# Expert weights of a mixture of experts fetched as pairs of tiles instead of single tiles

### Which function is being tuned?

```python
def _moe(tokens, router_w, router_bias, w_gate, w_up, w_down):
    ...
    xb = xpad[row_tok].reshape(n_blocks, MOE_BLOCK, D)

    def expert_block(args):
        xblk, e = args
        h = jax.nn.silu(xblk @ w_gate[e]) * (xblk @ w_up[e])
        return h @ w_down[e]

    yb = lax.map(expert_block, (xb, block_e)).reshape(P, D)
```

### What was edited?

Two rows of a weight matrix that follow each other go to one partition: row 256 j + 2 p + r of the matrix is now in partition p of tile 2 j + r, where it was row 128 k + p in partition p of tile k. Tiles 2 j and 2 j + 1 come in one transfer of 1 MB with 8 KB pieces, so there are six slots of two tiles and six semaphores. The transposes of x and h take every second column, to match. `AHEAD` goes from 3 to 4, so that a pair is never cut; the order becomes gate tiles 4 to 7, up 0 to 7, gate 0 to 3 of the next block, down 0 to 7.

```diff
--- before.py
+++ after.py
@@ -1024,9 +1024,9 @@
                 sp.dma_start(order[:], a["order"].to_broadcast([P, NE + NG + MAX_OVER + 1])).then_inc(in_c, 16)
                 sp.dma_start(below[:], a["below"].rearrange("s p c -> p s c")).then_inc(in_c, 16)
                 weights = expert_weights(a, layer)
-                for c in range(RAW):
-                    sp.dma_start(raw[:, c], weights[c // KT][0, :, c % KT, :]).then_inc(w_in, 16)
-                sp.wait_ge(w_in, 16 * RAW)
+                for c in range(RAW // 2):
+                    sp.dma_start(raw[:, 2 * c:2 * c + 2], weights[c // (KT // 2)][0, :, c % (KT // 2)]).then_inc(w_in, 16)
+                sp.wait_ge(w_in, 8 * RAW)
 
             @block.gpsimd
             def _(pool):
@@ -1146,11 +1146,16 @@
 
 
 RAW, RING = 12, 8
-AHEAD = 3
+AHEAD = 4
 
 
 def expert_weights(a, layer):
-    return [a[n][layer].rearrange("e (k p) n -> e p k n", p=P) for n in ("moe_w_gate", "moe_w_up", "moe_w_down")]
+    return [a[n][layer].rearrange("e (k p r) n -> e p k r n", p=P, r=2) for n in ("moe_w_gate", "moe_w_up", "moe_w_down")]
+
+
+def paired(v, k):
+
+    return v[:, (k // 2) * 2 * P + k % 2:(k // 2 + 1) * 2 * P:2]
 
 
 def phase_experts(nc, a, scr, ident, layer, table, raw):
@@ -1173,7 +1178,7 @@
         xh, xl = sb("xh", [P, KT, P], F32R), sb("xl", [P, KT, P], F32R)
         hh, hl = sb("hh", [P, KT, P], F32R), sb("hl", [P, KT, P], F32R)
         pg, pu, pd, pT = banks("pg", 2), banks("pu", 2), banks("pd", 2), banks("pT", 2)
-        raw_in = [sem(f"raw_in{i}") for i in range(RAW)]
+        raw_in = [sem(f"raw_in{i}") for i in range(RAW // 2)]
         x_in, x_t, x_hi, x_lo = sem("x_in"), sem("x_transposed"), sem("x_hi"), sem("x_lo")
         hi, lo, used = sem("w_hi"), sem("w_lo"), sem("chunk_used")
         sg_ok, h_ok, h_t, h_hi, h_lo = sem("silu_ready"), sem("h_ready"), sem("h_transposed"), sem("h_hi"), sem("h_lo")
@@ -1203,22 +1208,20 @@
                 def load(b, i, experts):
                     which, k, nxt = ORDER[i]
 
-
-                    if k > 0:
-                        first_next = i + 1 < NCH and ORDER[i + 1][1] == 0
-                        sp.wait_ge(lo, b * NCH + place(i) + (2 if first_next else 1))
+                    if (which, k) != (UP, 0):
+                        sp.wait_ge(lo, b * NCH + place(i) + (4 if (which, k) == (GATE, KT - 2) else 2))
                     slot = place(i) % RAW
-                    sp.dma_start(raw[:, slot], weights[which][bass.ds(experts[nxt], 1), :, k, :]
-                                 .rearrange("o p n -> (o p) n")).then_inc(raw_in[slot], 16)
-
-
-                for i in range(RAW - AHEAD, NCH):
+                    sp.dma_start(raw[:, slot:slot + 2], weights[which][bass.ds(experts[nxt], 1), :, k // 2]
+                                 .rearrange("o p r n -> (o p) r n")).then_inc(raw_in[slot // 2], 16)
+
+
+                for i in range(RAW - AHEAD, NCH, 2):
                     load(0, i, (0, 1))
 
                 def body(b):
                     experts = [sp.value_load(table[0:1, bass.ds(b + n, 1)], min_val=0, max_val=NE - 1)
                                for n in range(2)]
-                    for i in range(NCH):
+                    for i in range(0, NCH, 2):
                         load(b, i, experts)
 
                 turns(sp, body, bound, 1)
@@ -1231,7 +1234,7 @@
                 def transpose_x(half):
                     for k in range(4):
                         last = pe.transpose(pT[half][:, k * P:(k + 1) * P],
-                                            xb[:, (4 * half + k) * P:(4 * half + k + 1) * P], ident[:])
+                                            paired(xb, 4 * half + k), ident[:])
                     last.then_inc(x_t, 1)
 
                 def multiply(b, c, out, lhs, k):
@@ -1272,12 +1275,12 @@
                         if i == GATE_END:
                             pe.wait_ge(x_in, b * 16 + 32)
                             transpose_x(0)
-                        if (which, k, nxt) == (GATE, AHEAD - 2, 1):
+                        if (which, k, nxt) == (GATE, AHEAD - 3, 1):
                             for half in range(2):
                                 pe.wait_ge(h_ok, b * 2 + half + 1)
                                 for kk in range(4):
                                     last = pe.transpose(pT[half][:, kk * P:(kk + 1) * P],
-                                                        hs[:, (4 * half + kk) * P:(4 * half + kk + 1) * P], ident[:])
+                                                        paired(hs, 4 * half + kk), ident[:])
                                 last.then_inc(h_t, 1)
                         if (which, k) == (DOWN, 4):
                             transpose_x(1)
@@ -1296,7 +1299,7 @@
                 act.dma_start(xb[:], xs[0]).then_inc(x_in, 16)
 
                 def split_hi(b, c):
-                    act.wait_ge(raw_in[c % RAW], b * (16 * NCH // RAW) + 16 * (c // RAW + 1))
+                    act.wait_ge(raw_in[c % RAW // 2], b * (16 * NCH // RAW) + 16 * (c // RAW + 1))
 
                     act.wait_ge(used, b * NCH + c + 1)
                     act.activation(wh[:, c % RING], raw[:, c % RAW], ACT.Copy).then_inc(hi, 1)
```

### What did one profiled run look like?

How to read it: one execution, slowest core, us unless ns; L and a number is a source line. 1 busy time by engine, 2 the same in 40 slices (tenths; PEclk the granted TensorE clock), 3 DMA queues, 4 the chain that set the end, 5 groups by cost and what they waited for, 6 DMA issues and landing times. The chain is left out here.

```text
span 2235.9 us, 29673 instructions
## 1 busy us (share of the span) xinstructions
PE 1928.3 (86%) x8577; PEld 1528.8 (68%) x8577; DVE 1558.6 (70%) x1845; ACT 1223.2 (55%) x1486; POOL 172.1 (8%) x215
## 2 busy tenths in 40 slices
PE   6699999999697499999999991788399999999992
PEld 1578687777586377777777770567277777777772
DVE  4775757485424488888888886224388888888885
ACT  4223121313311378787888883222288888878783
POOL 0013131232100100000000001000100000000002
PEclk9799999999797699999999995897599999999996
DMA  9365747465622699999999983130699999999994
GB/s 340 125 217 159 244 122 258 145 218 157 236 96 96 231 362 375 375 379 375 380 366 385 365 329 131 48 114 22 234 376 365 382 370 380 375 376 379 376 378 157
DMA packets 194658, 603.53 MB, mean 270 GB/s; under 512 B 21912, under 2 KB 33320, under 8 KB 193981
## 3 DMA queue, kind: packets, MB, share of 16 engines
q1 hardware_dynamic: 170474, 519.66, 62.3%
q10 hardware_dynamic: 13540, 46.16, 5.2%
q0 software_dynamic: 10608, 37.28, 5.1%
HBM read 550.03 MB, written 52.99 MB: 270 GB/s over the span
## 5 line engine op out<-in xcount | busy, mean ns | idle before, releaser
L1362 DVE TENSOR_TENSOR moe_wl<-raw,moe_wh 128x1024 fp32r<-128x1024 f32 x774 | 895.7, 1219 | 151.8 <-ACT moe_wh L1302 147.0
L1302 ACT ACTIVATE moe_wh<-raw 128x1024 fp32r<-128x1024 f32 x774 | 751.4, 1052 | 21.0 <-PE moe_pg L324 20.6
L322 PE MATMUL moe_pg<-moe_wh,moe_xh 128*128 128x512 f32 x524 | 213.7, 408 | 31.9 <-DVE moe_wl L1362 31.9
L322 PE MATMUL moe_pd<-moe_wh,moe_hh 128*128 128x512 f32 x512 | 208.1, 407 | 4.5 <-DVE moe_wl L1362 0.9
L322 PE MATMUL heads_pj<-heads_wh,hTh 128*128 128x512 f32 (+1 forms) x512 | 198.1, 387 | 14.5 <-DVE heads_rt L730 9.2
L323 PE MATMUL moe_pg<-moe_wl,moe_xh 128*128 128x512 f32 x524 | 206.3, 394 | 0.0
L324 PE MATMUL moe_pg<-moe_wh,moe_xl 128*128 128x512 f32 x524 | 206.2, 394 | 0.0
L322 PE MATMUL moe_pu<-moe_wh,moe_xh 128*128 128x512 f32 x512 | 202.5, 395 | 0.0
L324 PE MATMUL moe_pd<-moe_wh,moe_hl 128*128 128x512 f32 x512 | 200.3, 391 | 0.0
L323 PE MATMUL moe_pd<-moe_wl,moe_hh 128*128 128x512 f32 x512 | 200.0, 391 | 0.0
L324 PE MATMUL moe_pu<-moe_wh,moe_xl 128*128 128x512 f32 x512 | 199.6, 390 | 0.0
(11 more groups left out here) (264 smaller groups left out, 2967.8 us busy)
## 6 DMA issues: line engine op xcount, KB each, us to landing
raw<-in_moe_w_gate_dram SPq DMA_DIRECT2D x262, 512.0 KB, 6.2
raw<-in_moe_w_up_dram SPq DMA_DIRECT2D x256, 512.0 KB, 5.8
raw<-in_moe_w_down_dram SPq DMA_DIRECT2D x256, 512.0 KB, 7.4
head_raw<-in_w_mod_dram SPq DMA_DIRECT2D x80, 512.0 KB, 4.5
moe_xb<-xs_scr ACTq DMA_DIRECT2D x36, 512.0 KB, 6.8
ys_scr<-moe_yb ACTq DMA_DIRECT2D x34, 512.0 KB, 7.5
head_raw<-in_ret_w_in_dram SPq DMA_DIRECT2D x32, 512.0 KB, 5.1
xs_scr<-heads_zero POOLq DMA_DIRECT2D x25, 512.0 KB, 7.2
```

What stands on the lines that cost most here:

```text
L322: pe.matmul(out, lhs[0], rhs[0], start=start, stop=False)
L1302: act.activation(wh[:, c % RING], raw[:, c % RAW], ACT.Copy).then_inc(hi, 1)
L1362: dve.tensor_tensor(wl[:, c % RING], raw[:, c % RAW], f(wh[:, c % RING]), ALU.subtract).then_inc(lo, 1)
```

### How fast was the old version?

| what | value |
|---|---|
| median of 3 runs | 2240.03 us (2237.47 to 2240.47) |
| span of the profiled execution | 2235.9 us |
| PE busy | 1928.3 us, 86% of the span |
| DVE busy | 1558.6 us, 70% |
| ACT busy | 1223.2 us, 55% |
| splits on DVE, `moe_wl`, x774 | 895.7 us, 1219 ns each |
| splits on ACT, `moe_wh`, x774 | 751.4 us, 1052 ns each |
| fetches of expert tiles, 512 KB each | x774, median 5.8 to 7.4 us from issue to landing |
| stores of a block's result (`ys_scr<-moe_yb`) | x34 |

### What was predicted before the run?

TensorE was taken to set the pace in the expert stage, busy 96.94 of 100 us. Terms 1.36 - 0.1 - 0.37 = +0.9 us a block, by 32 blocks +28 us; forecast 2266 us, range 2236 to 2290 us.

### What happened to the run time?

Run time went up by 1.5%.

The changed kernel takes 2273.07 us (median of 4 runs, 2271.6 to 2275.91) against 2238.93 us for the kernel before (4 runs, 2237.47 to 2240.47). The ratio is 1.0149, 95% interval 1.0136 to 1.0163: slower by 34.1 us, or 1.5%.

The account below looks back on a forecast made before the run.

Parts of the forecast that it names:

- Larger pieces take nothing off the path.: Expert-stage weight transfers: tiles land about 6 us after issue, twelve slots give about 18 us, so larger transfers gain nothing.
- TensorE comes one tile earlier, VectorE does not.: At the transposes of hs, TensorE arrives 1.36 us earlier; VectorE still makes sixteen splits first, so one tile is left behind.
- The term of -0.1 us: Per block: the transposes of hs end near 27.4 us after the x transposes instead of 27.5 us.
- The extra gate tile covers the split of h and gives 0.37 us back.: After the transposes of hs, one more gate tile hides the split of h, where TensorE loses an estimated 0.37 us.
- The sum.: Expert-stage block: 1.36 - 0.1 - 0.37 = +0.9 us, by 32 blocks +28 us.
- The stride-2 reads of the transposes I put at nothing.: Transposes reading every second column were taken to cost nothing extra; if they cost, the time is more.
- The other side, 2228 us.: Strongest way to faster: early splits make hs ready one tile sooner, only 0.37 us a block gained; chance of faster 0.14.

### Why was the prediction right on the main cause, and which terms were off?

The main cause is the new order, not the transfers. With `AHEAD` at 4 and the transposes of hs (the block's h) still behind gate tile 1, TensorE reaches these transposes one tile (1.36 us) earlier. VectorE still makes sixteen splits before it forms hs, and TensorE waits: a block of the expert stage takes 37.26 us instead of 36.27 us. Over 32 blocks that is 31.7 of the 34.1 us. When VectorE formed hs one tile earlier in the changed kernel, and nothing else was altered, it took 2238.5 us, the time of before (ratio 1.0002). When the new order alone (`AHEAD` at 4, transposes behind gate tile 1) was put into the kernel before, it took 2266.0 us.

- **"Larger pieces take nothing off the path."** Right. The forecast said that transfers come in time although the DMA engines look 98% busy. After the change their share in 1000 to 1100 us fell from 0.98 to 0.89 and nothing became faster; no engine waits for a weight transfer in either trace. With `AHEAD` at 4 and the old layout, transfers of 1 MB gave 2264.3 us and those of 512 KB 2266.0 us, 37.14 and 37.10 us a block. By the Trainium skill, "DMA: Bandwidth & Descriptors", section "Bandwidth", transfers should be gathered to 1 MiB or more for 75% or more of the peak rate; its figures are of transfers issued by GpSimd, and these are issued by SyncE. The DMA engines moved 376 GB/s at a share of 0.98 before and 362 GB/s at 0.89 after, so more for each busy microsecond, which fits. The times show no gain from it, as nothing waited for the rate.
- **"TensorE comes one tile earlier, VectorE does not."** Right, and it is the main cause. VectorE was forecast to start hs 25.57 us after the x transposes, as before; it started 25.76 us after them (25.53 us before). So the transposes of hs end 1052.40 - 1024.80 = 27.6 us after the x transposes, where they were forecast at 27.4 us and before ended at 1044.46 - 1016.96 = 27.5 us. The term of -0.1 us was +0.1 us. VectorE now idles for 1.56 us before the splits that follow ScalarE's SiLU, instead of 1.37 us, which is most of its delay. The SiLU comes one tile sooner in the order, which would explain it, but that was not tried by itself.
- **"The extra gate tile covers the split of h and gives 0.37 us back."** The mechanism was right, the size a little low. From the end of the transposes of hs to the next x transposes it was 1053.22 - 1044.46 = 8.76 us for six tiles, and became 1062.06 - 1052.40 = 9.66 us for seven. One tile of 1.36 us more would be 10.12 us, so 0.46 us came back. When the transposes of hs in the changed kernel were moved one tile later, one gate tile alone was left to cover the split; the wait of the weight load for the down tiles was back, and the kernel took 2250.2 us.
- **The sum.** Forecast: 1.36 - 0.1 - 0.37 = 0.9 us a block. Measured: 1.36 + 0.1 - 0.46 = 1.0 us (0.99 by the block). By 32 blocks the forecast sum is +28 us, which on 2240.03 us gives 2268 us; the forecast was put at 2266 us, and the time is 2273.07 us. The two terms that were off, by +0.2 us and by -0.09 us a block, partly cancel.
- **"The stride-2 reads of the transposes I put at nothing."** This step missed, by a small amount. The load of a strided operand takes 202 to 209 ns instead of 140 ns. The eight transposes of hs span 0.87 us instead of 0.79 us where nothing is waited for, and when the changed kernel had its transfers of 1 MB in the old layout, without the stride, a block took 37.14 us where the strided one takes 37.26 us: 0.12 us by 32 is 4 us. The two expert stages of these two kernels last 1217.8 and 1221.7 us, which is the same 4 us. The medians, 2264.3 and 2273.07 us, are 8.8 us apart, but they come from different sessions. The rest of that gap, and the last 2 to 3 us of the loss, lie outside the expert stages; that part took from 1044 to 1050 us in the six profiled executions, with no cause shown.
- **The other side, 2228 us.** The forecast's way to a faster kernel was hs ready a tile sooner, with only the gain of 0.37 us a block left. Such a kernel was made, by moving hs one tile earlier, and it stayed at 2238.5 us. The gain is there: from the transposes of hs to the next x transposes it takes 1017.38 - 1006.83 = 10.55 us, where 9.56 us before and one tile of 1.36 us more make 10.92 us. But from there to the next transposes of hs it takes 1043.08 - 1017.38 = 25.70 us, where 26.71 us before and one tile less make 25.35 us. So 0.37 us was gained and 0.35 us lost again. In these 0.35 us are the strided x transposes, 0.04 us more for each of two sets of four, and a new wait for a split at the up tiles, which the order with `AHEAD` at 4 has in every kernel: the weight load sits idle there for 0.4 us a block, of which the matmuls lose about 0.15 us (one comes 0.38 us after its neighbour instead of 0.227 us). That the earlier SiLU causes it fits the timelines; it was not tried by itself. The last 0.1 us or so has no cause shown.

### What carries over to other kernels?

Where several engines meet at fixed places of one order, a constant that shifts the order moves each meeting by its own number of steps: write down for each engine what it does before the meeting, before and after, and look for a producer that ends within a fraction of a microsecond of its consumer. A busy share of 98% does not by itself make a resource the bound: look in the view of waits for something that waits for it. Here nothing did, and lowering the share to 89% gained nothing. When a layout is changed for the sake of transfers, price what other engines then read at a stride.

### What did the runs show of the hardware?

TensorE's load of a 128x128 float32 operand for a transpose took 140 ns from neighbouring columns and 202 to 209 ns at a stride of two elements (8 bytes). These are medians; single loads of hs took 137 to 144 ns and 194 to 219 ns. The longer loads stand in every kernel with the new layout and in none without it. In a run of eight, the pitch rose from 0.79/8 = 0.099 us to 0.87/8 = 0.109 us, so that only about 10 ns of the 60 to 70 ns more for a load show in the time of the run. The Trainium skill, "SBUF — State Buffer", section "Door 1: The DMA port swizzle", says that the lines of SBUF have 16 bytes, that two hits in a line are enough for full bandwidth, and that float32 can so be strided up to four for free; by that, a stride of two would cost nothing. The runs show 60 to 70 ns more for a load, and the measurement decides.
